# Gated delta rule on one core: masking, merge and 32x32 transpose of two value heads in one VectorE operation each

### What does this kernel compute?

```python
m = jnp.where(strict, jnp.einsum('bhid,bhjd->bhij', kb, kc) * decay, 0.0)
rhs = jnp.concatenate([kb * jnp.exp(gcum)[..., None], vc * bc[..., None]], axis=-1)
sol = lax.linalg.triangular_solve(eye + m, rhs, left_side=True, lower=True, unit_diagonal=True)
w, u = sol[..., :dk], sol[..., dk:]
v_new = u - jnp.einsum('bhid,bhdv->bhiv', w, s)
...
gdn_w_in: (D_MODEL, GDN_IN), 16 value heads of 128, 8 key heads
```

### Which lines change?

`turned`, `cut` and `merge` of levels 1 to 4 were called for each value head; `turned(lv)`, `cut_both(lv)` and `merge_both(lv)` do both heads in one operation of 2 x 160 elements for each partition. They wait until TensorE has finished the products of head 1, and raise the semaphore by two, so TensorE's waits for either head are met together. The first transpose, `turned(0)`, moves behind the loop over the heads. TensorE's and ScalarE's programs are the same.

```diff
@@ -1611,10 +1611,25 @@
                     m = cs[q, C_MASK + lv * ROWS:C_MASK + (lv + 1) * ROWS]
                     return m.unsqueeze(1).broadcast_to([m.shape[0], TT, ROWS])
 
-                def turned(lv, v):
-                    dve.wait_ge(gdn["u"].sem, gdn["u"].at(s, after(lv, v)))
-                    dve.transpose(c_T[:, v].rearrange("p t n -> p (t n)"), c_U[:, v].rearrange("p t n -> p (t n)"))\
-                       .then_inc(gdn["t"].sem, gdn["t"].by)
+                def turned(lv):
+
+                    dve.wait_ge(gdn["u"].sem, gdn["u"].at(s, after(lv, 1)))
+                    dve.transpose(c_T.rearrange("p v t n -> p (v t n)"), c_U.rearrange("p v t n -> p (v t n)"))\
+                       .then_inc(gdn["t"].sem, 2 * gdn["t"].by)
+
+                def banks5(j):
+                    return msc[:, j:4:2, 0:TT * ROWS].rearrange("p v (t n) -> p v t n", t=TT)
+
+                def cut_both(lv):
+                    dve.wait_ge(gdn["p_mm"].sem, gdn["p_mm"].at(s, product(lv, 1)))
+                    mask = cs[:, C_MASK + lv * ROWS:C_MASK + (lv + 1) * ROWS].unsqueeze(1).unsqueeze(1)
+                    dve.tensor_tensor(c_P, banks5(0), mask.broadcast_to([P, 2, TT, ROWS]), ALU.mult)\
+                       .then_inc(gdn["p"].sem, 2 * gdn["p"].by)
+
+                def merge_both(lv):
+                    dve.wait_ge(gdn["y_mm"].sem, gdn["y_mm"].at(s, product(lv, 1)))
+                    dve.tensor_tensor(c_U, c_U, banks5(1), ALU.subtract).then_inc(gdn["u"].sem, 2 * gdn["u"].by)
+                    turned(lv)
                 for v in range(2):
                     dve.wait_ge(gdn["kk"].sem, gdn["kk"].at(s, v))
                     dve.wait_ge(gdn["dt"].sem, gdn["dt"].at(s, v))
@@ -1627,7 +1642,7 @@
                     dve.wait_ge(gdn["ml"].sem, gdn["ml"].at(s, v))
                     eye = cs[:, C_EYE:C_EYE + ROWS].unsqueeze(1).broadcast_to([P, TT, ROWS])
                     dve.tensor_tensor(c_U[:, v], eye, c_P[:, v], ALU.subtract).then_inc(gdn["u"].sem, gdn["u"].by)
-                    turned(0, v)
+                turned(0)
 
                 dve.wait_ge(gdn["qkm"].sem, gdn["qkm"].at(s))
                 qk5 = tiles5(d_qk)
@@ -1638,9 +1653,7 @@
 
                 def cut(lv, v):
                     dve.wait_ge(gdn["p_mm"].sem, gdn["p_mm"].at(s, product(lv, v)))
-                    if lv < SMALL:
-                        ins = dve.tensor_tensor(c_P[:, v], bank5(v, 0), small_mask(lv), ALU.mult)
-                    elif lv == SMALL:
+                    if lv == SMALL:
                         ins = dve.tensor_copy(c_P5[:, v], bank4(v, 0, slice(0, P)))
                     else:
                         q = slice(2 * ROWS, P)
@@ -1653,9 +1666,7 @@
                 def merge(lv, v):
                     dve.wait_ge(gdn["y_mm"].sem, gdn["y_mm"].at(s, product(lv, v)))
                     four = units(v, PT)
-                    if lv < SMALL:
-                        ins = dve.tensor_tensor(c_U[:, v], c_U[:, v], bank5(v, 1), ALU.subtract)
-                    elif lv == SMALL:
+                    if lv == SMALL:
                         for lo, hi in ((0, 1), (2, 3)):
                             less(d_U[QUADS[lo], four, QUADS[hi]], bank4(v, 1, QUADS[lo]))
                         ins = less(t64[QUADS[1], v, :, QUADS[0]], bank4(v, 1, QUADS[1], PT * ROWS))
@@ -1663,13 +1674,15 @@
                         q = slice(0, 2 * ROWS)
                         ins = less(d_U[q, four, 2 * ROWS:P], bank4(v, 1, q, 0, 2 * ROWS))
                     ins.then_inc(gdn["u"].sem, gdn["u"].by)
+                for lv in range(1, LEVELS):
                     if lv < SMALL:
-                        turned(lv, v)
-                for lv in range(1, LEVELS):
-                    cut(lv, 0)
-                    cut(lv, 1)
-                    merge(lv, 0)
-                    merge(lv, 1)
+                        cut_both(lv)
+                        merge_both(lv)
+                    else:
+                        cut(lv, 0)
+                        cut(lv, 1)
+                        merge(lv, 0)
+                        merge(lv, 1)
                     if lv == 3:
                         dve.wait_ge(gdn["kq"].sem, gdn["kq"].at(s, 1))
                         dve.tensor_tensor(
```

### What did one profiled run look like?

The page is one execution under the profiler, slowest core; times in us unless marked ns, Lnnn a source line. Parts: engine busy times, 40 slices in busy tenths (PEclk is TensorE's granted clock), DMA queues, the critical chain, the costliest instruction groups (busy, mean ns, idle before and its releaser), DMA issues.

```text
span 3169.8 us, 61780 instructions
## 1 busy us (share of the span) xinstructions
PE 3038.6 (96%) x25886; PEld 2905.6 (92%) x25886; DVE 1322.3 (42%) x1923; ACT 1018.8 (32%) x1771; POOL 1001.2 (32%) x412
## 2 busy tenths in 40 slices
PE   8999999998999999999999989999999889999997
PEld 8999997877999999999999988888988778999997
DVE  3212253335621222631213657776377656212136
ACT  1111126333331211432211355544354434321112
POOL 3333343221433333433333421111311104333332
PEclk9999999999999999999999989999999979999999
DMA  4222221222122222222222211212212111222222
GB/s 134 74 74 80 80 80 54 82 75 77 60 74 79 76 80 74 67 74 80 74 80 75 72 41 63 70 65 68 68 63 70 63 43 54 80 74 79 81 74 79
DMA packets 62319, 230.62 MB, mean 73 GB/s; under 512 B 8257, under 2 KB 10177, under 8 KB 58754
## 3 DMA queue, kind: packets, MB, share of 16 engines
q1 hardware_dynamic: 56898, 200.27, 19.6%
q10 hardware_dynamic: 5184, 26.74, 2.4%
HBM read 209.76 MB, written 17.22 MB: 72 GB/s over the span
## 4 chain that ended last, share of the span: by engine, by line
PE 82%; DVE 8%; issue 5%; ACT 3%; POOL 2%; DVEq 0%; ACTq 0%; POOLq 0%
PE gem L228 62%; PE gem L587 9%; POOL xl L537 2%; DVE work L1528 1%; PE msc L572 1%; PE msc L432 1%; PE msc L1212 1%; PE msc L1204 1%; DVE work L1625 1%; PE msc L754 1%; PE msc L1179 1%; DVE work L1728 1%; PE msc L762 1%; PE msc L1299 1%; POOL wl L283 1%
## 5 line engine op out<-in xcount | busy, mean ns | idle before, releaser
L283 POOL TENSOR_TENSOR wl<-raw,wh 128x1024 fp32r<-128x1024 f32 x368 | 938.2, 2549 | 2090.6 <-ACT wh L246 2090.6
L246 ACT CAST wh<-raw 128x1024 fp32r<-128x1024 f32 x368 | 387.7, 1054 | 1421.4 <-PE gem L228 1398.8
L228 PE MATMUL gem<-xh,wh 128*128 128x320 f32 x2688 | 612.7, 309 | 5.0 <-POOL wl L283 5.0
L228 PE MATMUL gem<-xl,wh 128*128 128x320 f32 x2688 | 612.5, 309 | 0.0
L228 PE MATMUL gem<-xh,wl 128*128 128x320 f32 x2688 | 612.3, 309 | 0.0
L228 PEld LDWEIGHTS gem<-xh,wh 128*128 128x128 f32 x2688 | 449.1, 188 | 6.0 <-ACT work L329 5.4
L228 PEld LDWEIGHTS gem<-xh,wl 128*128 128x128 f32 x2688 | 449.4, 188 | 0.0
L228 PEld LDWEIGHTS gem<-xl,wh 128*128 128x128 f32 x2688 | 449.3, 188 | 0.0
L350 DVE TENSOR_TENSOR work<-work,gem 128x640 f32<-128x640 f32 x88 | 72.3, 821 | 879.5 <-PE gem L228 843.2
L228 PE MATMUL gem<-hh,wh 128*128 128x320 f32 x1792 | 409.0, 309 | 0.0
L228 PE MATMUL gem<-hl,wh 128*128 128x320 f32 x1792 | 408.6, 309 | 0.0
(11 more groups left out here) (267 smaller groups left out, 2934.7 us busy)
## 6 DMA issues: line engine op xcount, KB each, us to landing
raw<-wstream SPq DMA_DIRECT2D x368, 512.0 KB, 3.5
work<-gdn_s ACTq DMA_DIRECT2D x8, 1024.0 KB, 4.9
gdn_s_out<-work ACTq DMA_DIRECT2D x8, 1024.0 KB, 5.5
work<-gla_s ACTq DMA_DIRECT2D x4, 1024.0 KB, 5.6
gla_s_out<-work ACTq DMA_DIRECT2D x4, 1024.0 KB, 3.9
x<-x_in SPq DMA_DIRECT2D x2, 1280.0 KB, 8.0
y_out<-x SPq DMA_DIRECT2D x8, 320.0 KB, 2.2
gdn_p_out<-work ACTq DMA_DIRECT2D x8, 128.0 KB, 6.0
```

The costliest lines, as they stand in the source:

```text
L228: mm = pe.matmul(gem[:, par, s, 0:HALF], w, r[:, k, s * HALF:(s + 1) * HALF], start=(k == 0 and n == 0), stop=(k == kts - 1 and n == 2))
L246: act.copy(wh[:, par, :], raw[:, par, :]).then_inc(hi_ready.sem, hi_ready.by)
L283: pool.tensor_tensor(wl[:, par, :], raw[:, par, :], wh[:, par, :].bitcast(F32), ALU.subtract)\
```

### How fast was the old version?

| | |
|---|---|
| median of three runs | 3170.19 us (3168.99 to 3174.34) |
| span of the profiled execution | 3169.8 us |
| PE busy | 3038.6 us (96%) |
| PEld busy | 2905.6 us (92%) |
| DVE busy | 1322.3 us (42%), 1923 instructions |
| ACT busy | 1018.8 us (32%) |
| POOL busy | 1001.2 us (32%) |

### What was predicted before the run?

TensorE, busy 96% of the span, was taken to bound the kernel. Bare hand-offs of +0.27, +0.25 and +0.08 us made 0.6 us a step, over eight steps 4.8 us: 3175 us, range 3168 to 3183.

### What happened to the run time?

About level: a run takes 0.35% more time than it did.

| | before | after |
|---|---|---|
| median | 3169.78 us (3165.2 to 3181.76) | 3180.64 us (3177.91 to 3190.28) |
| ratio, 95% interval | | 1.0035 (1.0027 to 1.0042) |
| VectorE instructions, busy | 1923, 1322.3 us | 1819, 1310.1 us |

What follows compares the result with a forecast made beforehand.

Steps and rivals of the forecast that it cites:

- the likeliest case: Whole kernel: time within 0.2% of before, chance 0.62; slower had 0.32.
- what bounds the stage: GDN stage: TensorE, busy 96% of the span, bounds it; VectorE counts only where its result comes after the covering projection part.
- the price of the operations: VectorE's merged operations of 320 elements: mask or merge estimated at 485 ns, transpose at about 510 ns.
- the first hand-off: Before level 1: first head's 40 products no longer run ahead of the second transpose but follow the merged one, +0.27 us.
- the hand-offs after levels 3 and 4: Merge and transpose of both heads in one, begun after both heads' products, end about 0.08 us later at each place.
- The mask of level 4: Merged mask, for which weight loads wait 1.25 us, gives up the first head 0.17 us later.
- eight equal steps: GDN stage: the same loss of 0.6 us in each of eight steps, 4.8 us together.
- The strongest other side: Chains after levels 3 and 4 end 0.2 us earlier, free mask: 3167 us; faster by over 0.2% had chance 0.06.

### Why was the prediction right in kind and short in size?

The prediction said slower by 4.8 us, 3175 us with a range of 3168 to 3183; 3180.64 us was measured, 10.9 us slower. The range held, the direction was right, and the likeliest case, a change within 0.2%, was not what came.

**Right: what bounds the stage.** It said that VectorE's busy time buys nothing there, and that only hand-offs count which no projection part covers (matmuls of the next head's projections, which TensorE does between the products). VectorE lost 12 us of busy time, and TensorE, which runs the same program, fell behind by 10.7 us while it built the inverses (eight steps of the GDN stage, one for each pair of heads, six levels each). With the operations merged only where a part covers them the time was that of before (1.0005, 0.9994 to 1.0016).

**Right: the price of the operations.** Estimated from 318 ns for 160 elements and 820 for 640, the merged mask and merge were put at 485 ns and the transpose at 510; 486, 489 and 513 were measured. The Trainium skill, VectorE: DVE Perf Modes, section "The TRN2 errata", gives (N+151)/0.96 ns for a float32 addition of two tensors; estimates worked out from it are 491 ns at 320 elements and 324 at 160. The traces agree: 486 to 489 ns, and 322 to 325 for operations of 160 elements that stand alone (the means of all, 307 and 318, hold overlapped ones).

**Right: the first hand-off.** Before level 1 the loss was put at 0.27 us a step, since the first head's products can no longer run ahead; the changed kernel lost 0.27. The exact match is in part luck: 0.07 us of it went away when the merged operations raised their semaphore by one, and that effect, told next, was not in the sum.

**Mis-sized: the hand-offs after levels 3 and 4.** The prediction put 0.08 us each on the merge and transpose that release levels 4 and 5. TensorE's wait went from 0.24 to 0.51 us at both (medians of steps 1 to 7), 0.27 us each. Half of that is an effect that the sum did not have: the merged operations began 93 ns after the semaphore that released them, where the operations per head began after 23. With the increment set to one instead of two they began after 23 to 24 ns again and both waits shrank by 0.14 us. The time did not follow within its interval (1.0033, 1.002 to 1.0045), so what this is worth in time stays open. The mask of level 4 was put at 0.17 us; TensorE's wait there rose by 0.34 us on average, and by 0.05 with the increment at one. Over steps 1 to 7 these three places and level 1 cost 7.7 us, where the sum had 4.2.

**The step that failed: eight equal steps.** The sum took 0.6 us eight times. The last step has no projection parts at all, so every hand-off of it is bare. The trace shows 3.3 us lost in this step alone, and 7.4 us in the other seven; of the 5.9 us that the sum missed, 2.7 lie in the last step and 3.2 in the mis-sized hand-offs. TensorE's waits in the last step rose by 7.8 us, of which 4.5 us came back inside its blocks of products: four stops, 5.2 us together, at places where TensorE takes up new instructions became one of 0.6 us. With the last step alone put back to one operation per head, its stretch went from 35.1 to 30.4 us and the kernel to 1.0022 (1.0013 to 1.0032).

**The main cause.** Merging takes away the overlap of the two heads, and it costs time wherever no projection part stands in its place. Before, VectorE worked on head 0 while TensorE multiplied head 1; after, VectorE starts when both are multiplied and TensorE starts when both are masked or transposed. TensorE's waits at the start of the blocks grew by 15.5 us over the eight steps, from 46.7 to 62.2; with the increment at one they grew by 9.9. Keeping one operation per head but starting only when both heads' products were done cost 1.0025 (1.0014 to 1.0036) by itself, partly in a place where the prediction saw none: VectorE's later finish pushed its convolution back, and the copy behind it released the second products of level 5 after 0.61 us instead of 0.38. In the changed kernel that copy also came about 0.25 us later, but TensorE, having waited before level 5, came later too, and the wait did not grow (0.35 us); this part of the cost belongs to that run alone. The rest is the longer operation with its separate wait; the runs do not part these two in time.

The strongest other side, that 320 elements cost hardly more than 160, did not hold: 489 against 307 ns. The Trainium skill, VectorE: DVE Perf Modes, section "Rules for kernel authors", says of chained VectorE operations that fusing them for speed does not help, and to minimize their count, not the semaphores. That does not carry over to this case, where another engine waits for each half: 104 operations fewer, 0.35% slower.

### What carries over to other kernels?

Two half-size operations that feed another engine in turn are a pipeline; before merging them, find the wait that each half releases, and merge only where other work covers it. Look at the last pass of a loop by itself: its filler is often gone, and a sum of equal passes misses it. A delay on an engine with slack is paid at the next place where that engine comes last, after its own filler work, so follow it that far.

### What did the runs show of the hardware?

- A VectorE instruction that raises its semaphore by two began 93 ns after its release, one that raises it by one after 23 ns, with size and operands the same (32 merges and 40 transposes). In the trace the wait then stands as an instruction of its own, of about 21 ns, ahead of the operation: VectorE has 427 semaphore instructions in the changed kernel, 331 before and 331 with the increment at one.
- In the dense blocks of products TensorE stopped for 0.2 to 1.7 us with no semaphore to hold it: 19 stops, 15.0 us, in the eight steps before, 12 stops, 9.9 us, after. In the last step before, three of them ("issue") lie 46 + 80 + 2 and 78 + 50 matmuls apart, 128 each time, which with their weight loads is 256 instructions:

```profile
2555.10 0.63 PE L1212 MATMUL msc<-work 32*32 32x32 f32 x46 [0.65 <-issue]
2556.17 1.14 PE L1204 MATMUL msc<-work 32*32 32x32 f32 x80 [0.44 <-DVE work L1616]
2557.15 0.24 PE L1212 MATMUL msc<-work 32*32 32x32 f32 x2
2558.84 1.28 PE L1212 MATMUL msc<-work 32*32 32x32 f32 x78 [1.46 <-issue]
2560.41 1.00 PE L1204 MATMUL msc<-work 32*32 32x32 f32 x50 [0.28 <-DVE work L1616]
2562.59 0.59 PE L1204 MATMUL msc<-work 32*32 32x32 f32 x27 [1.18 <-issue]
```

- All 105 such stops in the six traces, each over 0.2 us, lie a multiple of 256 TensorE instructions apart, and each ended 1.2 to 1.6 us after a packet of instructions had landed. At the four places of the last step where it stopped before, the changed kernel's packets had landed 1.5 to 2.3 us earlier, and it did not stop: its longer waits for VectorE had left time for the fetch. The page's DMA row for instructions (packets, MB, share), the same in both kernels:

```profile
q8 instruction: 204, 3.34, 0.4%
```

- That is 16 KB a packet. The Trainium skill, Runtime: NRT & Kernel Launch, section "Instruction fetch mechanics", says that instructions are refilled in blocks of 16 KiB, mostly hidden. The packets agree with the size; in these blocks the refill was not hidden, as far as places and times show it. No run here changed the fetch itself.
- TensorE's granted clock was 0.58 in the last step's inverse before and 0.50 after, between its two levels and at the lower one, 1.2 GHz, in a step where it was busy 16.9 and 16.5 us of 26. The lower clock does not by itself explain the loss of that step: with operations merged only where covered, the step ran per head with 24.7 of its 31.6 us at the lower level and took as long as before (31.8 us, 21.9 of them at the lower level); the changed kernel took 35.1 us, 28.6 of them at it. The stretches before and after:

```profile
2547.00:2573.00 26.00, 16.90 (x753) 14.96 (x754) 16.42 (x50) 4.17 (x13) 0.00 (x0) 0.58 0.02 4
```

```profile
2555.00:2581.00 26.00, 16.54 (x752) 14.57 (x752) 11.33 (x28) 3.77 (x12) 0.00 (x0) 0.50 0.02 4
```
